# Feed-forward up products with a moving operand of 512 columns, and the upper part of the SwiGLU rows made by ScalarE

**Profile.** The page is one execution under the profiler, slowest core; times in us unless marked ns, Lnnn a source line. Parts: engine busy times, 40 slices in busy tenths (PEclk is TensorE's granted clock), DMA queues, the critical chain, the costliest instruction groups (busy, mean ns, idle before and its releaser), DMA issues.

```text
span 2673.5 us, 48898 instructions
## 1 busy us (share of the span) xinstructions
PE 2596.1 (97%) x19438; PEld 2425.2 (91%) x19438; DVE 2060.5 (77%) x2783; ACT 1532.4 (57%) x2198; POOL 189.3 (7%) x257
## 2 busy tenths in 40 slices
PE   8999998999999999999999999998999999998999
PEld 8899988998988999899989899986999999886999
DVE  4678766988989898888889788576787777576654
ACT  4643455777877777777778543545433433545432
POOL 2001020000000000000000111012011010121000
PEclk9999998999999999999999999999999999999999
DMA  7277533998989898989899678431577577431452
GB/s 288 111 295 301 203 139 135 336 353 316 369 316 359 325 356 330 344 329 355 334 344 360 252 282 305 166 139 51 213 301 299 217 301 270 157 119 48 166 190 87
DMA packets 76821, 679.21 MB, mean 254 GB/s; under 512 B 8640, under 2 KB 8768, under 8 KB 27968
## 3 DMA queue, kind: packets, MB, share of 16 engines
q1 hardware_dynamic: 55440, 599.09, 60.0%
q0 software_dynamic: 21168, 77.08, 7.2%
HBM read 675.09 MB, written 1.05 MB: 253 GB/s over the span
## 4 chain that ended last, share of the span: by engine, by line
PE 82%; DVE 9%; ACT 4%; issue 3%; DMA 2%; POOL 0%; DVEq 0%; SPq 0%; ACTq 0%; POOLq 0%
PE ps L1697 22%; PE ps L1698 22%; PE ps L1699 22%; PE ps L2222 10%; DVE w_parts L1462 2%; DMA ring<-wstream 2%; ACT w_parts L927 1%; DVE a_lo L1469 1%; PE ps L2187 1%; PE ps L2231 1%; PE ps L2197 1%; DVE xT L1538 1%; DVE pT L1070 1%; ACT sq L609 1%; PE ps L1991 0%
## 5 line engine op out<-in xcount | busy, mean ns | idle before, releaser
L1697 PE MATMUL ps<-a_hi,w_parts 128*128 128x256 f32 x2544 | 728.4, 286 | 13.8 <-DVE a_lo L1089 6.3
L1698 PE MATMUL ps<-a_lo,w_parts 128*128 128x256 f32 x2544 | 721.0, 283 | 0.0
L1699 PE MATMUL ps<-a_hi,w_parts 128*128 128x256 f32 x2544 | 720.8, 283 | 0.0
L1462 DVE TENSOR_TENSOR w_parts<-ring,w_parts 128x1024 fp32r<-128x1024 f32 x448 | 547.9, 1223 | 61.8 <-ACT w_parts L927 60.0
L1697 PE MATMUL ps<-w_parts 128*112 128x256 f32 x1792 | 519.0, 290 | 0.0
L1697 PEld LDWEIGHTS ps<-a_hi,w_parts 128*128 128x128 f32 x2544 | 488.7, 192 | 24.8 <-issue 16.8
L1698 PE MATMUL ps<-w_parts 128*112 128x256 f32 x1792 | 498.7, 278 | 0.0
L1699 PE MATMUL ps<-w_parts 128*112 128x256 f32 x1792 | 498.7, 278 | 0.0
L1698 PEld LDWEIGHTS ps<-a_lo,w_parts 128*128 128x128 f32 x2544 | 488.9, 192 | 1.5 <-issue 1.4
L1699 PEld LDWEIGHTS ps<-a_hi,w_parts 128*128 128x128 f32 x2544 | 489.0, 192 | 0.0
L927 ACT ACTIVATE w_parts<-ring 128x1024 fp32r<-128x1024 f32 x448 | 472.0, 1054 | 4.8 <-DMA ring<-wstream 4.6
(11 more groups left out here) (250 smaller groups left out, 4070.3 us busy)
## 6 DMA issues: line engine op xcount, KB each, us to landing
ring<-wstream SPq DMA_DIRECT2D x378, 1536.0 KB, 8.1
proj<-astream POOLq DMA_DIRECT2D x144, 512.0 KB, 6.1
cst<-consts SPq DMA_DIRECT2D x1, 1692.0 KB, 14.9
vtok<-crow POOLq DMA_DIRECT2D x3, 512.0 KB, 4.1
xT<-x_in SPq DMA_DIRECT2D x1, 1024.0 KB, 4.9
out<-xT SPq DMA_DIRECT2D x1, 768.0 KB, 3.3
proj<-wpool SPq DMA_DIRECT2D x1, 512.0 KB, 15.4
out<-xT SPq DMA_DIRECT2D x1, 256.0 KB, 3.3
```

The source lines that it names most:

```text
L1462: nc.vector.tensor_tensor(up_lo[:, n % 2, at], ring[:, s, at], up_hi[:, n % 2, at], ALU.subtract).then_inc(xup_lo, 1)
L1697: mm(o, stationary[0], moving[0], start=start, stop=False, skip_group_check=True)
L1698: mm(o, stationary[0], moving[1], start=False, stop=False, skip_group_check=True)
L1699: return mm(o, stationary[1], moving[0], start=False, stop=stop, skip_group_check=True)
```

**Old kernel.**

| | before |
|---|---|
| time, median of 3 (lowest, highest) | 2674.87 us (2674.59, 2676.7) |
| the profiled execution: its own time, its span | 2675.17 us, 2673.5 us |
| granted TensorE clock, mean of the span | 0.994 |
| busy: TensorE, its weight loads | 2596.1 us (97%), 2425.2 us (91%) |
| busy: VectorE, ScalarE, GpSimd | 2060.5 (77%), 1532.4 (57%), 189.3 us (7%) |
| chain that ended last, by engine | PE 82%, DVE 9%, ACT 4%, issue 3%, DMA 2% |
| HBM read | 675.09 MB, 253 GB/s over the span |

**Reference program.**

```python
def swiglu(h, wg, wu, wd):
    return (jax.nn.silu(h @ wg) * (h @ wu)) @ wd

mod = silu_c @ w_ada[layer] + b_ada[layer]      # second block: nine vectors of 1024 a layer
x = x + 0.5 * g1 * swiglu_2(h, ffn_w1[layer, 0], ffn_w3[layer, 0], ffn_w2[layer, 0])
```

**Patch.** In a joined chunk (all chunks but the first ten of feed-forward 2) the activations' upper and lower parts are one moving operand of 512 columns: w_hi meets both at once, in a PSUM bank of its own for gate and for up, and w_lo meets the upper part, added to the bank's first half. The two halves of a bank are then summed: ScalarE copies the second halves to SBUF, VectorE adds the first halves, ScalarE applies SiLU in place. In every chunk the copy of the SwiGLU rows into `hid_hi` moves from VectorE to ScalarE, and in the two-block chunks VectorE's add and product stand around the second modulation block.

```diff
+JOIN_AT = FINAL_AT + 2
...
-        a_hi = sb("a_hi", [P, KB, T], fp32r)
-        a_lo = sb("a_lo", [P, KB, T], fp32r)
+        a_parts = sb("a_parts", [P, 2, KB, T], fp32r)
+        a_hi, a_lo = a_parts[:, 0], a_parts[:, 1]
...
+        def joined(f, c):
+
+            return f != 2 or c >= JOIN_AT
...
+        def gu_bank(f, c):
+
+            if not joined(f, c):
+                return 4 + c % 2
+            return 4 + 2 * ((c + (f == 2)) % 2)
...
 # ScalarE, chunk(c)
-                    act.wait_ge(gu_ready, r + (base + c + 1))
-                    if base + c >= 2:
-                        act.wait_ge(hid_ready, r + (base + c - 1))
-                    nc.scalar.activation(sg[:, c % 2, :], ps[:, 4 + c % 2, 0:T], ACT.Silu)\
-                        .then_inc(sg_ready, 1)
+                    if joined(f, c):
+                        act.wait_ge(gu_ready, r + (base + c + 1))
+                        if base + c >= 2:
+                            act.wait_ge(hid_ready, r + (base + c - 1))
+                        gu = ps[:, gu_bank(f, c):gu_bank(f, c) + 2, :]
+                        nc.scalar.activation(sm[:, c % 2::2, :], gu[:, :, T:2 * T], ACT.Copy).then_inc(gu_copied, 1)
+                        act.wait_ge(gu_added, r + (added_before(f) + c + 1))
+                        nc.scalar.activation(sg[:, c % 2, :], sg[:, c % 2, :], ACT.Silu).then_inc(sg_ready, 1)
+                    else:
...
+                    act.wait_ge(hid_raw, r + (base + c + 1))
+                    act.wait_ge(split_used, r + (q0 + c - 1))
+                    nc.scalar.activation(hid_hi[:, c % 2, :], hid[:, c % 2, :], ACT.Copy).then_inc(hid_top, 1)
...
 # VectorE, chunk(c)
-                    for i in blocks:
-                        at = b0 + i
-                        ada_block(at, 0, mod_all[:, at:at + 1])
+                    for i in blocks[:1]:
+                        ada_block(b0 + i, 0, mod_all[:, b0 + i:b0 + i + 1])
+                    if joined(f, c):
+                        dve.wait_ge(gu_ready, r + (base + c + 1))
+                        gu = ps[:, gu_bank(f, c):gu_bank(f, c) + 2, :]
+                        dve.wait_ge(gu_copied, r + (added_before(f) + c + 1))
+                        nc.vector.tensor_tensor(sm[:, b::2, :], sm[:, b::2, :], gu[:, :, 0:T], ALU.add)\
+                            .then_inc(gu_added, 1)
+                    for i in blocks[1:]:
+                        ada_block(b0 + i, 0, mod_all[:, b0 + i:b0 + i + 1])
                     dve.wait_ge(sg_ready, r + (base + c + 1))
...
-                    nc.vector.tensor_tensor(hid[:, b, :], sg[:, b, :], ps[:, 4 + b, T:2 * T], ALU.mult)\
-                        .then_inc(hid_raw, 1)
+                    if joined(f, c):
+                        nc.vector.tensor_tensor(hid[:, b, :], sg[:, b, :], hid[:, b, :], ALU.mult).then_inc(hid_raw, 1)
+                    else:
...
                     dve.wait_ge(hid_raw, r + (base + c + 1))
-                    nc.vector.tensor_copy(hid_hi[:, b, :], hid[:, b, :]).then_inc(hid_top, 1)
                     dve.wait_ge(hid_top, r + (base + c + 1))
...
 # TensorE, up(c)
+                    if f == 2 and c == JOIN_AT:
+                        pe.wait_ge(final_std, 1)
...
+                        if joined(f, c):
+                            hi, lo = parts(stage, c, at, at + P)
+                            bank = gu_bank(f, c) + g
+                            mm(ps[:, bank, :], hi, a_parts[:, :, k, :], start=k == 0, stop=k == KB - 1,
+                               skip_group_check=True)
+                            ins = mm(ps[:, bank, 0:T], lo, a_hi[:, k, :], start=False, stop=k == KB - 1,
+                                     skip_group_check=True)
+                            continue
```

More of the change, by code:

```diff
@@ L238, in build @@
         gu_ready = sem("gu_ready")
+        gu_copied = sem("gu_copied")
+        gu_added = sem("gu_added")
         sg_ready = sem("sg_ready")
@@ L329, in after, with added_before @@
             engine.wait_ge(chain[name], counts[name])
+        def joined(f, c):
+            return f != 2 or c >= JOIN_AT
+        def added_before(f):
+            return chunks_before(f) - (JOIN_AT if f >= 2 else 0)
+        def gu_bank(f, c):
+            if not joined(f, c):
+                return 4 + c % 2
+            return 4 + 2 * ((c + (f == 2)) % 2)
         def chunks_before(f):
@@ L902, in chunk @@
                         .then_inc(hi_ready, 1)
-                    act.wait_ge(gu_ready, r + (base + c + 1))
-                    if base + c >= 2:
-                        act.wait_ge(hid_ready, r + (base + c - 1))
-                    nc.scalar.activation(sg[:, c % 2, :], ps[:, 4 + c % 2, 0:T], ACT.Silu)\
-                        .then_inc(sg_ready, 1)
+                    if joined(f, c):
[7 more added lines that the diff above has]
+                    else:
+                        act.wait_ge(gu_ready, r + (base + c + 1))
+                        if base + c >= 2:
+                            act.wait_ge(hid_ready, r + (base + c - 1))
+                        nc.scalar.activation(sg[:, c % 2, :], ps[:, 4 + c % 2, 0:T], ACT.Silu)\
+                            .then_inc(sg_ready, 1)
+                    act.wait_ge(hid_raw, r + (base + c + 1))
+                    act.wait_ge(split_used, r + (q0 + c - 1))
+                    nc.scalar.activation(hid_hi[:, c % 2, :], hid[:, c % 2, :], ACT.Copy).then_inc(hid_top, 1)
                 lead, rounds = ffn_loop(n)
@@ L1404, in chunk @@
                     dve.sem_inc(tile_used, 1)
-                    for i in blocks:
-                        at = b0 + i
-                        ada_block(at, 0, mod_all[:, at:at + 1])
+                    for i in blocks[:1]:
[8 more added lines that the diff above has]
+                        ada_block(b0 + i, 0, mod_all[:, b0 + i:b0 + i + 1])
                     dve.wait_ge(sg_ready, r + (base + c + 1))
                     dve.wait_ge(split_used, r + (q0 + c - 1))
-                    nc.vector.tensor_tensor(hid[:, b, :], sg[:, b, :], ps[:, 4 + b, T:2 * T], ALU.mult)\
-                        .then_inc(hid_raw, 1)
+                    if joined(f, c):
+                        nc.vector.tensor_tensor(hid[:, b, :], sg[:, b, :], hid[:, b, :], ALU.mult).then_inc(hid_raw, 1)
+                    else:
+                        nc.vector.tensor_tensor(hid[:, b, :], sg[:, b, :], ps[:, 4 + b, T:2 * T], ALU.mult)\
+                            .then_inc(hid_raw, 1)
                     dve.wait_ge(hid_raw, r + (base + c + 1))
-                    nc.vector.tensor_copy(hid_hi[:, b, :], hid[:, b, :]).then_inc(hid_top, 1)
                     dve.wait_ge(hid_top, r + (base + c + 1))
```

**Outcome.** New time over old: 1.0189, so slower.

| | before | after |
|---|---|---|
| time, median (lowest, highest) | 2675.78 us (2674.59, 2677.26), 4 runs | 2725.86 us (2724.61, 2726.95), 4 runs |
| ratio, 95% interval | | 1.0189 [1.0173, 1.0205], slower by 1.9% |
| the profiled execution: its own time, its span | 2675.17, 2673.5 us | 2725.21, 2723.5 us |
| TensorE matmuls | 19,438 | 17,838 |
| chain that ended last: PE, DVE, ACT | 82%, 9%, 4% | 57%, 25%, 10% |

The kernel is 50 us slower; the prediction was 2719 us, range 2699 to 2736.

A forecast was written before the change was run, and what follows sets the result against it. It took TensorE as the limit before and a ScalarE-VectorE loop as the limit in two-block chunks after; 38 us (loop) + 11 (last chunks) - 5 (joining) = +44 us, thus 2719 us, range 2699 to 2736.

The forecast's parts named there:

- TensorE is the limit before: All joined chunks: columns set TensorE's pace; 1,600 joinings save 2 to 5 ns each, 5 us off, chunk about 8.54 us.
- The ring: 9.4 us: Two-block chunks, four feed-forwards: ScalarE-VectorE loop of 9.4 us, 0.85 us over TensorE's chunk; 11 chunks each, 38 us in all.
- Slack takes up the first five chunks: Two-block chunks: about 4 us between VectorE's result and its down product absorbs the loop's excess for five of 16 chunks.
- The last chunk adds 2 to 3 us: End of four feed-forwards: the last chunk starts with the lag and has a longer chain, 2 to 3 us each, 11 us.
- The other side: Loop's parts overlap enough to stay under 8.54 us; only TensorE's saving is left, 2669 us; faster by over 0.2% given 0.04.

**Why the prediction held, and where its terms were off.**

The main cause of the 50 us is a ring between two engines that each go through their instructions in order. ScalarE's copy of the SwiGLU rows' upper part (into `hid_hi`) waits for VectorE's product and stands ahead of the next tile's weight copy; VectorE's subtraction waits for that weight copy, and its add, both modulation blocks and the next product stand behind the subtraction. The ring takes 9.18 us in chunks with two modulation blocks, and TensorE would need 8.43. With the copy put back on VectorE alone the kernel took 2661.8 us, 15 under before, and the joined chunks ran at 8.43 us; with the same instructions and only ScalarE's order changed, the weight copy ahead of the copy into `hid_hi`, it took 2681.9; with both modulation blocks ahead of the add, which makes a link of the ring 0.57 us longer, it took 2762.6, each two-block chunk at 9.75. Neither half of the change costs by itself: the joined operand alone is the kernel at 2661.8, and the copy on ScalarE alone, put into the kernel before, measured 2676.9 against 2676.8, because the ring without the 512-column add (0.60 us) fits into 8.63 us. Together they cost 50.

Step by step:

- *TensorE is the limit before, and 1,600 joined products save 2 to 5 ns each, 5 us in all.* The direction held, the size missed. A chunk fell from 8.63 to 8.43 us; spread over 16 products that is 12.5 ns each, 20 us in all. The figure was taken from 512-column matmuls with a stationary operand of 112 columns, each standing behind another of 512, where 0.235 us each was seen. With 128 columns a product of one 512 and one 256 takes 0.347 us, about 0.23 for the first and 0.115 for the second; three of 256 take 0.358 by their number in a full stretch, and 0.36 by the chunk's length (8.63 us measured, where the prediction had 8.59). The Trainium skill, page "TensorE: Matmul & The Clock Gate", section "Back-to-back issue gap", gives a matmul alone its columns over 2.4 GHz plus a fixed 2.5 ns; by that, an estimate, one matmul fewer would be worth 2.5 ns. The same section of the Trainium skill says that in a stream of pairs both the weight load and the matmul set the spacing. The measured 12.5 ns is on the side of the second sentence; which of the two, the load left out or the longer stream, brings it was not tried.
- *The ring: 9.4 us.* The mechanism held; it measured 9.18. Most terms were added as durations, but consecutive instructions of an engine overlap by some 0.05 to 0.1 us (the add lasts 0.68 us and the next instruction starts 0.60 us behind it). By starts, from ScalarE's copy to its next one, the links are 0.33, then 1.93 for the weight copy, 3.57 for VectorE's subtractions, 1.15 for a block, 0.60 for the add, 1.14 for a block and 0.46 for the product.
- *Slack takes up the first five chunks.* The prediction's 4 us of slack had no row behind it. It failed in three of four feed-forwards: it was seen only where the ring begins in mid-course: in the feed-forward whose first ten chunks are not joined, TensorE made six chunks at 8.43 us and then met the ring at 9.18. In the others there was no slack to use. In two of them TensorE waited for the weights of the third chunk already (0.8 and 0.7 us): ahead of these weights ScalarE has the copy of the second halves, the SiLU behind VectorE's add, the copy into `hid_hi` behind the product, and the SiLU of the modulation row. And in all three the chunks with one block run at 8.60 us, above 8.43, so no lead is won; before, VectorE won it in first chunks of 5.85 to 7.55 us. 51 chunk distances were in the ring, not 44, at about 0.75 us, not 0.85: 39 us for 38, two errors that cancel, which is luck.
- *The last chunk adds 2 to 3 us, 11 in all.* Too small: the wait was 3.5 to 4.3 us in four feed-forwards and 0.8 in the fifth, which has no ring and so shows the longer chain alone: 17 us; behind the four long ones TensorE ran at half clock for most of 24 matmuls, another 8 us that the prediction did not have. With the copy back on VectorE the wait is 0.30 us and the half clock is gone. Granted clock: 0.51 to 0.62 behind these waits, and as low behind the four of 3.6 to 4.4 us in the kernel with both blocks ahead of the add; in the kernel where ScalarE's weight copy goes first, waits of 2.6, 2.7 and 3.1 us left it at 1.00 and one of 2.4 us did not. The Trainium skill, page "TensorE: Matmul & The Clock Gate", section "What's actually happening", says that an idle TensorE falls back to 1.2 GHz. The traces agree for the eight waits of 3.5 us and more.
- *The other side: the ring stays under TensorE's pace and the time is about 2669 us.* It did not come about in the changed kernel, but it is what the kernel with the copy back on VectorE does, at 2662.

The prediction, +44 us, and the measured +50 thus agree closer than their terms do: 15 us more saved, 6 more lost at the ends, 8 on the clock, and some 6 in the first chunks. The ring was seen rightly; that the sum came within 7 us is in part luck.

**What to carry to other kernels.**

When work is moved from one engine to another, ask what stands behind it in the new engine's order, not only how busy that engine is: ScalarE had 43% of its time free and the move still closed a ring. Add up the ring by the distances between starts and compare it with the pace of the limiting engine; a ring at 8.6 of 8.63 us is free, and the next 0.6 us put on any link of it is paid nearly whole in every chunk. If a change has two parts, price each one and the two together.

**What was not expected of the hardware.**

- A wait of TensorE of 3.5 to 4.3 us costs more than itself: the 24 matmuls behind such a wait took 4.5 to 5.3 us instead of 2.9, in four of four cases, and 4.3 to 5.0 us behind four waits of 3.6 to 4.4 us in the kernel with both blocks ahead of the add. A wait of 0.30 us cost nothing more, and of four waits of 2.4 to 3.1 us one did, that of 2.4 us. What decides there was not tried.
- One fp32r matmul of 512 columns in place of two of 256 saved 12.5 ns a product, where TensorE looked bound by columns alone.
- Outside the feed-forwards the stretches at half clock differ from one profiled execution to the next. The share of the clock not granted, added up over stretches of 2 us, came to 18 us before the change, to 13 and 16.5 us with the copy alone on ScalarE and with it back on VectorE, and to 30 us with ScalarE's weight copy first, of which 2 us or so were in a feed-forward. In the changed kernel it came to 29 us, of which 10 lie behind the four long waits.
